# Constant matmuls ahead of and within row 0 of x, and in two pauses of the pool stage, in an eight-core two-layer decoder trunk

## The edit

GpSimd fills a new tile `idle_in`, 128x512 f32 ones, right behind `ones`; it lies where later `sum_tmp` and the diagonals do. `idle(b, n, src)` issues n f32 matmuls of the 128x128 `ones` and a 128x512 source into bank b, with start and stop set; nobody reads what they write, and they signal nothing. They stand at four places: two ahead of row 0; two in row 0's last piece, whose tiles 0 to 2 now run through all their nine matmuls first and tile 3's three behind; one on `band` into bank 7 ahead of the first windows; one on `band` into bank 0 behind the fifth windows, ahead of the first up group. New waits: for `idle_ready` at the start, and for the load of `band` ahead of the first windows. Nothing is removed.

```diff
+IDLE_FIRST, IDLE_ROW, IDLE_POOL = 2, 2, 1
...
+        idle_in = at("idle_operand", [P, HALF], F32, SC + 1024)
...
             gp.memset(ones[:, :], 1.0).then_inc(consts_ready, 1)
+            gp.memset(idle_in[:, :], 1.0).then_inc(idle_ready, 1)
...
+            def idle(b, n, src):
+
+                for _ in range(n):
+                    pe.matmul(bank(b), ones[:, :], src[:, :], start=True, stop=True)
+
             pe.wait_ge(consts_ready, 1)
+            pe.wait_ge(idle_ready, 1)
+            idle(3, IDLE_FIRST, idle_in)
             for n, (_, c0, c1) in enumerate(X_PIECES[:FIRST_PIECES]):
...
+                def first_row(tiles):
+                    pe.wait_ge(vg_hi_done, 1)
+                    pe.wait_ge(xg_hi, n + 1)
+                    for t in tiles:
+                        pe.matmul(bank(t, VG), xg_hi_t(0, t * P, P), vg_hi[:, 0:VG], start=True, stop=False)
+                    pe.wait_ge(xg_lo, n + 1)
+                    for t in tiles:
+                        pe.matmul(bank(t, VG), xg_lo_t(0, t * P, P), vg_hi[:, 0:VG], start=False, stop=False)
+                    pe.wait_ge(vg_lo_done, 1)
+                    for t in tiles:
+                        pe.matmul(bank(t, VG), xg_hi_t(0, t * P, P), vg_lo[:, 0:VG], start=False, stop=False)
+
+                if n == FIRST_PIECES - 1:
+                    first_row(range(c0 // P, c1 // P - 1))
+                    idle(3, IDLE_ROW, idle_in)
+                    first_row([c1 // P - 1])
+                else:
+                    first_row(range(c0 // P, c1 // P))
...
             for j in range(KD + WINDOWS_AHEAD):
+                if j == 0:
+                    pe.wait_ge(band_s, 16)
+                    idle(7, IDLE_POOL, band)
                 if j < KD:
                     pool_windows(j)
+                if j == WINDOWS_AHEAD:
+                    idle(0, IDLE_POOL, band)
                 if j >= WINDOWS_AHEAD:
```

More of the change, by code:

```diff
@@ L257, in build @@
         consts_ready, q_zeroed, e_zeroed = sem("consts_ready"), sem("q_zeroed"), sem("e_zeroed")
+        idle_ready = sem("idle_ready")
         xg_hi, xg_lo, sq_done, sq_added = sem("xg_hi"), sem("xg_lo"), sem("sq_done"), sem("sq_added")
```

## What the kernel has to compute

```python
h = x
h = h + fox_attention(rmsnorm(h, g0), w_qkv, w_f, b_f, w_o)      # 16 heads of 64, causal, forget-gate bias
h = h + square(relu(rmsnorm(h, g1) @ w1_0)) @ w2_0               # 1024 -> 4096 -> 1024
h = h + pool_mixer(rmsnorm(h, g2), w_pool, pool_scale)           # trailing means over 2, 4, 8, 16 tokens
h = h + square(relu(rmsnorm(h, g3) @ w1_1)) @ w2_1
return rmsnorm(h, g_final)
```

## Baseline

| what | us |
|---|---|
| three runs | 529.57, 530.55, 555.59 |
| their median | 530.55 |
| the profiled execution, device time | 528.67 |
| its span on the slowest core, core 0 | 526.9 |
| spans of the eight cores | 524.3 to 526.9 |
| TensorE busy on core 0 | 509.2 (97%) |

### One profiled run, no edit

One profiled execution on the slowest core, in us unless ns is written; L12 is line 12 of the kernel. 1 busy time (PEld: TensorE's weight loads), 2 busy tenths in 40 slices (PEclk: granted clock), 3 DMA queues, 4 the chain that ended last, 5 costly groups with the idle time before them and its releaser, 6 DMA issues.

```text
span 526.9 us, 8483 instructions; the slowest of 8 cores (524.3 to 526.9 us)
## 1 busy us (share of the span) xinstructions
PE 509.2 (97%) x3400; PEld 473.1 (90%) x3400; DVE 396.3 (75%) x542; ACT 358.1 (68%) x610; POOL 22.7 (4%) x33
## 2 busy tenths in 40 slices
PE   4999999999999999999999999999999999999994
PEld 4998888899889998899999999999999878888883
DVE  2976578873388725889688899995887868898873
ACT  5956886643775436856657979894465669898851
POOL 1000001000000000000000130001000000000000
PEclk9989999999999999999999999999999989999998
DMA  8821412110312011131099998878888399999941
GB/s 196 297 78 56 160 40 81 41 40 3 120 40 81 1 71 50 41 121 41 1 282 338 333 336 308 250 267 277 285 261 260 87 314 297 342 346 318 336 156 40
DMA packets 27430, 92.11 MB, mean 175 GB/s; under 512 B 3584, under 2 KB 5120, under 8 KB 27392
## 3 DMA queue, kind: packets, MB, share of 16 engines
q1 hardware_dynamic: 27104, 91.42, 53.2%
q10 hardware_dynamic: 288, 0.16, 0.1%
HBM read 91.04 MB, written 0.52 MB: 174 GB/s over the span
## 4 chain that ended last, share of the span: by engine, by line
PE 78%; DVE 15%; issue 2%; DMA 2%; ACT 2%; SPq 0%; DVEq 0%; ACTq 0%
PE acc L1355 10%; DVE w_lob L833 8%; PE acc L1274 6%; PE acc L1273 6%; PE acc L1275 6%; PE acc L1255 4%; PE acc L1254 4%; PE acc L1253 4%; PE acc L1358 4%; PE acc L1557 3%; PE acc L1558 3%; PE acc L1559 3%; PE acc L1592 3%; PE acc L1590 3%; PE acc L1591 3%; PE acc L1292 2%
## 5 line engine op out<-in xcount | busy, mean ns | idle before, releaser
L833 DVE TENSOR_TENSOR w_lob<-w_rawb,w_hib 128x1024 fp32r<-128x1024 f32 x138 | 163.9, 1231 | 10.7 <-ACT w_hib L516 10.3
L516 ACT ACTIVATE w_hib<-w_rawb 128x1024 fp32r<-128x1024 f32 x138 | 137.6, 1047 | 3.0 <-DMA w_rawb<-in_weights 3.0
L1355 PE MATMUL acc<-h_parts,w_hib 128*128 128x288 f32 x256 | 62.9, 336 | 0.9 <-DVE act_sb L1100 0.9
L1355 PE MATMUL acc<-hidden_parts,w_hib 128*128 128x288 f32 x256 | 63.0, 340 | 0.0
L1358 PE MATMUL acc<-hidden_parts,w_lob 128*128 128x144 f32 x256 | 58.0, 232 | 0.0
L1358 PE MATMUL acc<-h_parts,w_lob 128*128 128x144 f32 x256 | 55.3, 236 | 0.6 <-DVE h_parts L1086 0.6
L1253 PE MATMUL acc<-w_hia,x_gain_parts 128*128 128x256 f32 x192 | 54.5, 284 | 0.0
L1255 PE MATMUL acc<-w_loa,x_gain_parts 128*128 128x256 f32 x192 | 54.3, 283 | 0.0
L1254 PE MATMUL acc<-w_hia,x_gain_parts 128*128 128x256 f32 x192 | 54.3, 283 | 0.0
L605 ACT ACTIVATE logit<-acc,neg_decay_cols,key_scale 128x144 f32<-128x144 f32 x128 | 49.9, 490 | 5.5 <-PE acc L1327 3.4
L1274 PE MATMUL acc<-x_gain_parts,w_hia 128*128 128x512 f32 x128 | 50.1, 391 | 0.0
(11 more groups left out here) (212 smaller groups left out, 1188.2 us busy)
## 6 DMA issues: line engine op xcount, KB each, us to landing
w_rawb<-in_weights SPq DMA_DIRECT2D x138, 512.0 KB, 7.7
w_rawa<-in_weights SPq DMA_DIRECT2D x21, 512.0 KB, 3.3
x_stage<-in_x_t SPq DMA_DIRECT2D x7, 512.0 KB, 10.9
w_vg_raw<-in_w_vg SPq DMA_DIRECT2D x7, 136.0 KB, 11.5
residual<-in_x_own SPq DMA_DIRECT2D x1, 576.0 KB, 6.5
w_rawq<-in_weights SPq DMA_DIRECT2D x1, 512.0 KB, 4.2
gain_row<-in_gain_out SPq DMA_DIRECT2D x1, 512.0 KB, 9.0
out<-y_nat SPq DMA_DIRECT2D x2, 256.0 KB, 2.3
```

The costliest lines, as they stand in the source:

```text
L516: act.activation(hi[:, :], raw[:, :], ACT.Copy).then_inc(w_hi, 1)
L833: dve.tensor_tensor(lo[:, :], raw[:, :], hi[:, :].bitcast(F32), ALU.subtract).then_inc(w_lo, 1)
L1355: wide = lambda: pe.matmul(dst[:, 0:Q2], hi[:, w], src[:, k * Q2:(k + 1) * Q2], start=first, stop=last)
```

## Timing with the edit

Run time stayed within half a per cent, down by 0.48%.

The changed kernel's median is 527.48 us over five runs (526.47 to 549.66), the kernel before's beside it on the same chip 529.65. The ratio is 0.9952, with a 95% interval of 0.9934 to 0.9969: 2.5 us less, between 1.6 and 3.5. That is well within 2%, and faster by more than the runs scatter. In the run of 549.66 us four cores of one die showed a lower granted clock than the others (0.92 to 0.97), and such runs are left out of every ratio. The profiled execution took 527.57 us (before: 528.67).

What follows compares the result with a forecast made beforehand. TensorE, busy 97% of the span and nearly always at 2.4 GHz, was taken as the bound; on core 0, 0 + 0.1 + 0.08 - 1.6 = -1.4 us. From the median, 530.55 - 1.45 gave 529.1 us, range 526.8 to 531.7.

Steps and rivals of the forecast that it cites:

- The fall in the pool stage: Core 0's clock at 1.2 GHz for 3.4 us from 423 us; such a fall was said to come on each core.
- the step: Pool stage: one idle matmul in each of two pauses holds the clock, winning 1.6 us on core 0.
- the sum of the prediction: All terms on core 0, start and pool stage together: -1.4 us, forecast at 0.60.
- rival 1: Pool stage: the fall stays, as thin matmuls rather than pauses bring it; 530.7 us, chance 0.18 together with rival 4.
- Rival 4: All four places: the six matmuls on constants do not count for the clock, or vanish; as rival 1, sharing its 0.18.
- The price of one: Any of the four places: one 512-column f32 idle matmul takes 0.86 us at 2.4 GHz, 1.71 at 1.2.
- The start: Rows 0 and 1: first pair hidden, earlier clock rise gains nothing; second pair makes row 1 0.4 us late on core 0.
- The +0.1 of the prediction: Cost on core 0 of the two idle matmuls ahead of row 0's last tile: +0.1 us, 0 to +0.4.
- The fall at 33 us: Behind the token statistics: a second clock fall, 0.66 over 33 to 38 us on core 0, on some cores only.
- rival 2: Behind the token statistics: the fall around 34 us also goes on the last core, 1.1 us more won; 528.0 us, chance 0.12.
- Rival 3: Row 0: second idle pair runs at 1.2 GHz on a slow core, row 1 2.9 us late; 531.6 us, chance 0.10.
- theory B: Start of the kernel: it brings about a microsecond too, beside the pool stage's gain; set up for the experiments, no chance given.

Runs made afterwards that it cites:

- e2: The full change without the two idle matmuls of the pool stage, against the kernel before: ratio 0.9995, 0.3 us less.
- e3: The kernel before once more, unchanged, as the scale for the others: ratio 1.0000.
- e4: Of the full change only the two idle matmuls ahead of row 0's last tile, against the kernel before: ratio 1.0001.
- e9: Of the full change only the two idle matmuls ahead of row 0, against the kernel before: ratio 1.0008, 0.4 us more.
- e1: The kernel before plus the two idle matmuls of the pool stage, nothing at the start, against the kernel before: ratio 0.9973, 1.4 us less.
- e5: The full change run again, unchanged, against the kernel before: ratio 0.9970, 1.6 us less.
- e10: The full change with one idle matmul in row 0 instead of two, against the kernel before: ratio 0.9964, 1.9 us less.
- e11: The kernel before plus the pool stage's two idle matmuls, token-statistics products spread two each behind row 7's first four tiles, against the kernel before: ratio 0.9982.
- e12: The full change with one idle matmul in row 0 and the statistics products spread as in e11, against the kernel before: ratio 0.9976.
- e8: As e1, but four one-column matmuls in each pool pause instead of one of 512 columns, against the kernel before: ratio 1.0012, 0.6 us more.
- e6: The kernel before plus only the idle matmul ahead of the first windows, against the kernel before: ratio 0.9984, 0.8 us less.
- e7: The kernel before plus only the idle matmul behind the fifth windows, against the kernel before: ratio 0.9980, 1.1 us less.

## Afterwards

### Why the prediction held, and where it did not

**The gain.** The fall in the pool stage goes, and with it 1.56 us on core 0, where the step said 1.6. Without the two idle matmuls of 512 columns 32 of 40 core profiles show that fall (before, e2, e3, e4, e9); with both it is none of 48 (after, e1, e5, e10, e11, e12). The pool part by itself measured -1.4 us (e1), the sum of the prediction. The account that went with it, pauses amid thin products, is only half right. In e8 the pauses were taken up by one-column matmuls, and six cores fell: what the 512-column ones bring is wide work, not the end of a pause. So rival 1 is refuted in its forecast that the fall stays, but its first words, thin matmuls rather than pauses, are borne out by e8. The rule of the Trainium skill, "TensorE: Matmul & The Clock Gate", section "Why this matters for your kernels", warns of idle gaps far longer than these between bursts of matmuls; that nothing else brings the low clock back was the prediction's reading of it. The traces do not agree with that reading: the clock fell behind pauses of 0.7 and 0.9 us, and in e8 with no pause to speak of. The measurement decides. Rival 4 falls in both its forms: the six matmuls stand in the trace, and they count; it is the one-column ones of e8 that did not.

**Its extent was misread.** The prediction said that such a fall comes on each of the eight cores. That holds for the execution it had; in e3, the same kernel, it was seven, and in e2 three. It set the cores with a double fall aside because they were not last. In its execution that was so, core 3 and core 7 ended ahead of core 0; but in the other five profiles with double falls (e2, e3, e4, e8, e9) a core with one was last each time. Such a core gets back 2.5 to 2.8 us (20.4 to 20.6 less 17.9). In e1 and e5 the time falls by 1.4 and 1.6 only, as a core that is late for another reason then ends last: core 5 in e1 with its fall in row 1, core 7 in e5 with its late row 1. So the sum, made for a core with a single fall, came out right partly by luck: neither was in it.

**The pauses.** The first idle matmul was priced at 0.08 us and cost 0.01 on core 0 (0.95 against 0.94); the second was to be hidden, and is. On the eight cores the first distance is 0.94 to 0.96 us, where it had been 0.94 to 0.97. The price of one, 0.86 us at 2.4 GHz and 1.71 at 1.2, holds: 0.84 us from the first's start to the window product, and 3.75 us for the two at the start, the last one's tail included.

**The start: the step that failed.** The prediction said of an earlier rise that it "in itself gains nothing", and put row 1 at 0.4 us late on core 0. Three things stood in its place. First, the rise came earlier on seven of eight cores and not as an exception (over all profiles 33 of 48 cores with the pair ahead of row 0 rise below 7.8 us, of the 64 without it none before 8.2), so the idle pair in row 0 ran at 2.4 GHz ahead of the wait, and row 1 was 0.06 late on core 0. Second, with an early rise the pause before row 1 grows, and a new fall can come in it or just behind it: 3.4 us at 1.2 GHz, 1.4 to 1.5 us lost in row 1. The trace of before holds none; without any idle work at the start it came on 6 of 56 core profiles (before, e1, e3, e6, e7, e8, e11), with the pair ahead of row 0 alone on 2 of 8 (e9), with both pairs on none of 24 (after, e2, e5). It goes with the length of the pause: of the eight pauses of 2.0 us or more in the fourteen profiles seven were followed by it, of the 104 shorter ones one (1.74 us, e7), and with both pairs the longest was 1.45 us (e5). With one idle matmul in row 0 a pause of 2.73 us passed without a fall (e10), and there was one fall, within row 0, on 16 cores (e10, e12). At 6 in 56 none of 24 would come by chance about once in 15 times, so that the second pair guards row 1 is likely rather than shown. Third, the cores that rise late still pay, up to 1.45 us at row 1 (e5). Gains and losses nearly cancel: -0.3 us, between -1.0 and +0.4 (e2). The +0.1 of the prediction lies in that interval, but it was made of other terms, so that it fits is luck.

**Rivals 2 and 3.** The fall at 33 us stayed on three cores of eight after, as before, so rival 2 did not come. Its price of 1.1 us fits the 1.2 that the fall costs there, and the three cores that have it are the last three. Rival 3's mechanism exists: in e4 two cores start row 1 1.8 and 1.9 us late, at or beyond the point that it named, and e4 gains nothing. With the pair ahead of row 0 it was at most 1.45. It set the last core in e5 (core 7, 1.09 late), but not whether the change wins.

**The number.** 529.1 was forecast and 527.48 came, 1.6 below, inside the range. Of this, 0.9 is the base: the median shown was 530.55, and the one measured beside the change 529.65. The other 0.7 is the difference of the medians, 2.17, less the 1.45 of the forecast. The repeat (e5) gave 1.6 us by its ratio, the first measurement 2.5, and their intervals overlap from 0.9957 to 0.9969. So theory B's microsecond is not confirmed; whether the start brings anything beyond the pool stage's part stays open, as e2's interval holds both signs.

### What to carry to other kernels

Where the granted clock falls in a stretch of narrow matmuls and short pauses, wide matmuls on constants in those pauses can hold it, and they cost nothing as long as each fits its pause at the present clock; narrow ones that take the same time did not. Such a fall comes on some cores and executions of the same kernel and not on others, so count it over several profiles, and price the gain on the cores that end last in most of them. Before an earlier rise is called harmless, look at the next pause: work that ends sooner leaves a longer one, in which the clock can fall again. And when a product is moved apart to fill a thin stretch, ask who waits for the last piece: in e11 that wait ate what a fall would have cost.

### What the runs showed of the hardware

- The granted clock at the start differs by core and run under the same program: up at 5.2 to 10.9 us in e5, at 16.65 on one core of e11. The column of the windows shows 1.00 ahead of the first record even there, while the durations tell of the lower level (row 1 in 5.0 us instead of 3.0).
- The falls seen in row 1 and in the pool stage last 3.4 us or twice that. In the pool stage they cost 1.3 to 1.6 us and 2.5 to 2.8; in row 1 a single one cost 1.4 to 1.5.
- Matmuls of one column that keep TensorE busy on record for 0.95 us in each pause left six falls on eight cores (e8); one of 512 columns in each left none on 48.
